# A hybrid decoder layer on eight cores: dilated units ordered by the parity of their queries, values two units behind the scores, quotients from PSUM, and first loads issued in the projections

## What was changed

It does six things.

1. The dilated units are taken as d4 0, d4 2, o16, h16 0, h16 1, d1 0 to 3, d4 1, d4 3. The first two have even queries only, the last two odd queries only. TensorE takes the values of unit n two units later (scores n+2, then values n-2; `LAG`). ES has 4 buffers, PD 6.
2. No copy to OD: Ln reads the denominators, and the quotient reads the numerators, from PSUM. The even half is shared and divided while the odd half is still being summed: ScalarE takes the even half in front of unit 1 of the next pair and the odd half in front of unit 3 (`SHARE`), VectorE in front of units 2 and 4 (`DIVIDE`). TensorE's values of unit 0 wait for the even quotients, those of unit 2 for the odd ones.
3. All products with the bias are VectorE's; GpSimd has none.
4. EB is loaded and exponentiated in four pieces, one per pair of heads. Keys and values of the first pairs are loaded in the projections, behind the last XT.
5. Sixteen `square` steps (slots 0 and 1) are moved to VectorE's blocks 5 to 8 of the projections, four each, on two buffers XNE; their loads stand on SyncE behind the XT loads of blocks 7 to 10. The first two XB loads are issued by GpSimd when six pairs of the dilated stage are done, and the first `choose` stands at the head of the forgetting stage.
6. Block 0 of the tail has three pairs of banks for y and other due times; every `rstd` but the last norm's has one operation less.

SBUF tiles are laid out anew so that these buffers don't overlap with what is in use.

```diff
 def dil_units():
-    return [("o16", 0)] + [("h16", u) for u in range(2)] + [("d4", r) for r in range(4)] + [("d1", k) for k in range(4)]
+    return ([("d4", 0), ("d4", 2), ("o16", 0)] + [("h16", u) for u in range(2)] + [("d1", k) for k in range(4)]
+            + [("d4", 1), ("d4", 3)])
...
         put(F + 2.0 * t, "wout", 0, t)
-        post(("post", 0, t, 0), F + 2.0 * t + 2.05, 0.6, 0.9)
-        pre(("pre", 0, t, 1), F + 2.0 * t + 3.8, 0.7, 2.0)
+        post(("post", 0, t, 0), W + 0.01, 0.66, 1.45)
+        pre(("pre", 0, t, 1), W + 2.25, 0.7, 2.85, 2.0)
...
-        put(end + 2.2 * t, "wxo", 0, t)
-        post(("post", 0, t, 1), end + 2.2 * t + 0.55, 0.6, 0.9)
-        pre(("pre", 0, t, 3), end + 2.2 * t + 2.3, 0.7, 2.0)
+        put(end + 0.5 * t, "wxo", 0, t)
+        key = ("post", 0, t, 1)
+        put(end + (0.5, 1.15, 1.8, 2.6)[t], "sq", key)
...
# sp_own
             for b in range(6, 12):
                 load_x(b)
+                if b >= 7 and b < 11:
+                    for q in range(4 * (b - 7), 4 * (b - 6)):
+                        if q >= 2:
+                            e.wait_ge(s_sqr, q - 1)
+                        e.dma_start(out=XNE[q % 2], in_=xns[q // 8][128 * (q % 8):128 * (q % 8) + 128, :]).then_inc(d_xe[q % 2], 16)
+
+            e.wait_ge(s_sqr, N_EARLY)
+            stored = len([n for n in STORED if n <= last0[9]])
+            for k in range(4):
+                e.wait_ge(d_est[k], 16 * ((stored - k + 3) // 4))
+                e.wait_ge(d_esv[k], 16 * 10)
+            load_keys(e, 0)
+            load_values(e, 0)
...
# dve_own
+            def square_early(q):
+                e.wait_ge(d_xe[q % 2], 16 * (q // 2 + 1))
+                e.scalar_tensor_tensor(out=XNE[q % 2], in0=XNE[q % 2], scalar=1.0, in1=XNE[q % 2], op0=ALU.mult,
+                                       op1=ALU.mult, accum_out=SS[q // 8][:, q % 8:q % 8 + 1]).then_inc(s_sqr, 1)
...
                 if b >= 8:
                     own_gates(b)
+                if 5 <= b < 9:
+                    for q in range(4 * (b - 5), 4 * (b - 4)):
+                        square_early(q)
...
# sp_dil
-            e.dma_start(out=EB, in_=dbias_d).then_inc(d_eb, 16)
-            load_keys(0)
-            load_values(0)
-            load_keys(1)
-            load_values(1)
+            for p in range(4):
+                e.dma_start(out=EB[:, 1280 * p:1280 * p + 1280], in_=dbias_d[:, 1280 * p:1280 * p + 1280]).then_inc(d_eb[p], 16)
+                if p == 0:
+                    load_keys(e, 1)
+            load_values(e, 1)
...
# pe_dil, weighted(n)
-                    if k >= 1:
-                        e.wait_ge(s_dod, 4 * k)
-                mult_done(e, n)
+                if k >= 1 and n % 11 in (0, 2):
+                    e.wait_ge(s_dot, 2 * k - 1 + (n % 11 == 2))
+                e.wait_ge(s_dmv, n + 1)
...
-            for n in range(N_DU):
+            for n in range(N_DU + LAG):
                 if n + 2 < N_DU:
                     scores(n + 2)
-                weighted(n)
+                if n >= LAG:
+                    weighted(n - LAG)
+
+        SHARE = {12: 0, 14: 1}
+        DIVIDE = {13: 0, 15: 1}
...
# act_dil
+            def share(k, par):
+                m = 2 * k + par
+                e.wait_ge(s_dp, 11 * k + (11 if par else 9))
+                if m >= 2:
+                    e.wait_ge(s_dot, m - 1)
+                for h in range(2):
+                    ins = e.activation(out=RCD[par][64 * h:64 * h + 64, :], in_=PSB[4 + 2 * h + par][64 - 64 * h:128 - 64 * h, :],
+                                       func=AF.Ln)
+                ins.then_inc(s_dln, 1)
+                e.wait_ge(s_dln, m + 1)
+                e.activation(out=RCD[par], in_=RCD[par], func=AF.Exp, scale=-1.0).then_inc(s_drc, 1)
...
# dve_dil
-            def emptied(k):
-                e.wait_ge(s_dp, 11 * (k + 1))
...
+            def divided(k, par):
                 X, p = PAIRS[k]
+                e.wait_ge(s_drc, 2 * k + par + 1)
+                for h in range(2):
+                    r = slice(64 * h, 64 * h + 64)
+                    ins = e.tensor_tensor(out=strided(DQ[r, p, CH * X:CH * (X + 1)], par, 2, 512), in0=PSB[4 + 2 * h + par][r, :],
+                                          in1=RCD[par][r, :], op=ALU.mult)
+                ins.then_inc(s_dot, 1)
...
# pool_dil
-            e.wait_ge(s_eb, 1)
-            for n in POOLED:
-                weigh(e, n, s_dmp)
+            e.wait_ge(s_dp, 66)
+            load_xb(e, 0)
+            load_xb(e, 1)
...
# dve_fox
             e.memset(RR[0], 0.0).then_inc(s_csv, 1)
-            for q in range(8):
-                square(q)
+            choose(0, 0)
             piece_out(FIRST[0])
...
-            for p in range(4):
+            for p in range(1, 4):
                 choose(0, p)
-            for q in range(8, 16):
-                square(q)
...
         def ybanks(tb, t):
-            lo = 2 * (t % 2) if tb == 0 else 4
+            lo = 2 * (t % 3) if tb == 0 else 4
```

More of the change, by code:

```diff
@@ L61, in put, with pre @@
         line.append((at, len(line), step))
-    def pre(key, at, gap, wait):
+    def pre(key, at, gap, wait, apply=None):
         put(at, "sq", key)
         put(at + gap, "rstd", key)
-        put(at + 1.2 * gap, "happly", key)
+        put(at + (apply or 1.2 * gap), "happly", key)
         put(at + wait, "htr", key)
@@ new lines, in bias_exp @@
+            def bias_exp(p):
+                e.wait_ge(d_eb[p], 16)
+                c = slice(1280 * p, 1280 * p + 1280)
+                e.activation(out=EB[:, c], in_=EB[:, c], func=AF.Exp).then_inc(s_eb, 1)
+            bias_exp(0)
+            for n in range(N_DU + 20):
+                for k, par in after(n, SHARE):
+                    if k < 8:
+                        share(k, par)
+                if n >= N_DU:
+                    continue
+                if n in (5, 16, 27):
+                    bias_exp(n // 11 + 1)
+                e.wait_ge(s_ds, n + 1)
+                if n >= 4:
+                    e.wait_ge(s_dmv, n - 3)
+                e.activation(out=ES[n % 4], in_=PSALL[:, 1024 * (n % 2):1024 * (n % 2) + 1024], func=AF.Exp).then_inc(s_de, 1)
```

235 lines of the change are left out of this document (101 added, 134 removed).

## What the kernel has to compute

```python
h = rmsnorm(x, g_mix_pre)
fq, fk, fv, fgate, dq, dk, dv = split(h @ w_in)
o_fox = forgetting_attention(...)      # causal; logits += c[t] - c[s], c = cumsum(log_sigmoid(fgate + b_f))
for window, dilation in ((128, 1), (512, 4), (2048, 16)):
    # query t attends to t - j*dilation, j = 0..window/dilation, with a T5 bias per distance
    outs, lses = dilated_branch(q, k, v, rel_bias, window, dilation)
o_dil = sum(softmax(lses) * outs)
x = x + rmsnorm(concat(o_fox, o_dil) @ w_out, g_mix_post)
x = x + rmsnorm(memory_cross_attention(rmsnorm(x, g_xattn_pre), rmsnorm(mem, g_mem)), g_xattn_post)
x = x + rmsnorm((silu(h @ w_gate) * (h @ w_up)) @ w_down, g_ffn_post)      # h = rmsnorm(x, g_ffn_pre)
```

## Where the time went without the edit

| what | us |
|---|---|
| three runs | 2875.21, 2876.53, 3038.3 |
| median | 2876.53 |
| the profiled execution | 2873.31 |
| its span (core 4, the slowest) | 2871.4 |
| spans of the eight cores | 2853.4 to 2871.4 |

### One profiled run, no edit

The page is one execution under the profiler, slowest core; times in us unless marked ns, Lnnn a source line. Parts: engine busy times, 40 slices in busy tenths (PEclk is TensorE's granted clock), DMA queues, the critical chain, the costliest instruction groups (busy, mean ns, idle before and its releaser), DMA issues.

```text
span 2871.4 us, 46477 instructions; the slowest of 8 cores (2853.4 to 2871.4 us)
## 1 busy us (share of the span) xinstructions
PE 2432.3 (85%) x15872; PEld 983.3 (34%) x16094; DVE 1109.3 (39%) x1533; ACT 1666.3 (58%) x2029; POOL 378.4 (13%) x426
## 2 busy tenths in 40 slices
PE   4889946554579999999999999998886499999997
PEld 1334434442223333333333333332333144444443
DVE  3551025554425545454433333322223333344422
ACT  2333334441468888888888888889875342333411
POOL 3430013232201111001111100000001111112111
PEclk8999966766789999999999999999998599999999
DMA  7851162205375544456554345301202034445464
GB/s 229 285 185 55 61 199 85 85 12 132 80 130 96 104 78 79 87 111 111 96 104 86 72 87 107 74 30 60 74 1 96 13 95 136 154 128 165 123 182 130
DMA packets 201169, 302.67 MB, mean 105 GB/s; under 512 B 58224, under 2 KB 109168, under 8 KB 200688
## 3 DMA queue, kind: packets, MB, share of 16 engines
q1 hardware_dynamic: 112512, 218.02, 24.7%
q0 software_dynamic: 70000, 61.74, 15.4%
q10 hardware_dynamic: 18432, 19.93, 2.0%
HBM read 324.68 MB, written 49.81 MB: 130 GB/s over the span
## 4 chain that ended last, share of the span: by engine, by line
PE 64%; ACT 11%; issue 8%; DMA 7%; DVE 7%; SPq 1%; POOL 1%; ACTq 0%; DVEq 0%; POOLq 0%
PE psall L1028 8%; PE psall L1009 8%; PE psall L1712 8%; PE psall L1005 7%; ACT P L1199 6%; PE psall L1068 6%; PE psall L1606 5%; PE psall L462 4%; PE psall L1079 4%; DMA XN<-xns 3%; PE psall L459 2%; PE psall L1658 2%; PE psall L752 2%; DMA DQ<-w_a 2%; PE psall L728 1%
## 5 line engine op out<-in xcount | busy, mean ns | idle before, releaser
L1199 ACT ACTIVATE P<-psall,RS 128x1024 bf16<-128x1024 f32 x960 | 1061.5, 1114 | 186.4 <-PE psall L1028 150.8
L1712 PE MATMUL psall<-HTf,WC 128*128 128x512 bf16 x1374 | 316.3, 383 | 3.3 <-ACT HTf L1782 1.3
L1068 PE MATMUL psall<-P,VW 128*64 128x512 bf16 x1920 | 299.1, 391 | 0.0
L1009 PE MATMUL psall<-WKV,XB 128*128 128x512 bf16 x902 | 238.6, 387 | 28.4 <-DVE KT L1295 11.0
L1005 PE MATMUL psall<-XB,WKV 128*128 128x512 bf16 x901 | 238.5, 387 | 24.0 <-DVEq L1273 10.4
L1028 PE MATMUL psall<-QAB,KT 64*128 64x512 bf16 x1024 | 199.9, 386 | 12.9 <-ACT P L1199 12.9
L1302 DVE TENSOR_TENSOR VW<-psall,VS 128x512 bf16<-128x512 f32 x120 | 83.0, 691 | 310.4 <-PE psall L1009 310.3
L1028 PE MATMUL psall<-QSEL,KT 64*128 64x512 bf16 x896 | 176.2, 390 | 28.7 <-ACT P L1199 25.4
L1712 PEld LDWEIGHTS psall<-HTf,WC 128*128 128x128 bf16 x1408 | 136.9, 99 | 167.9 <-issue 12.3
L1079 PE MATMUL psall<-P,WREP 128*32 128x512 bf16 x1920 | 192.0, 390 | 0.0
L1232 DVE SCALAR_TENSOR_TENSOR XN<-XN 128x1024 f32<-128x1024 f32 x120 | 146.2, 1219 | 96.6 <-DMA XN<-xns 96.4
(11 more groups left out here) (198 smaller groups left out, 2923.2 us busy)
## 6 DMA issues: line engine op xcount, KB each, us to landing
XN<-xns SPq DMA_DIRECT2D x120, 512.0 KB, 4.3
XB<-xTs POOLq DMA_DIRECT2D x15, 2048.0 KB, 21.5
XT<-xT SPq DMA_DIRECT2D x12, 2048.0 KB, 12.9
WC<-Wg_b SPq DMA_DIRECT2D x88, 256.0 KB, 2.7
WC<-Wu_b SPq DMA_DIRECT2D x88, 256.0 KB, 2.7
WC<-Wd_b SPq DMA_DIRECT2D x88, 256.0 KB, 2.7
DV_s<-ESV ACTq DMA_DIRECT2D x48, 192.0 KB, 5.5
X<-x_own SPq DMA_DIRECT2D x16, 512.0 KB, 6.0
```

Source lines behind the costliest of these rows:

```text
L1009: ins = e.matmul(ps, X_[:, kc, 128 * kt:128 * (kt + 1)], WKV[:, kc, 512:1024], start=(kc == 0), stop=(kc == 7))
L1068: e.matmul(O_ps[half][64 * h:64 * h + 64, c0:512], V[:, 128 * p + 64 * h:128 * p + 64 * h + 64], PR[n % NRING][:, 512 * h + c0:512 * h + 5 ...
L1199: e.activation(out=PR[n % NRING], in_=S2, func=AF.Exp, scale=RS[s % 2][:, kt:kt + 1]).then_inc(s_exp, 1)
L1712: ins = e.matmul(ps, WC[c % NWC][:, 128 * kc:128 * (kc + 1)], HT3[tb % 2][:, kc, :], start=(kc == 0), stop=(kc == 7))
```

## Timing with the edit

New time over old: 0.942, so faster.

| what | us |
|---|---|
| the changed kernel | 2711.86 (profiled), 2706.83 |
| ratio to the kernel before | 0.942, 95% interval 0.939 to 0.945 |
| span of the profiled run (core 4) | 2710.2, before 2871.4 |

The median of its four runs, 2797.75, includes two (2883.64 and 2919.11) in which the cores of one die showed a lower clock, which the ratio leaves out. A second measurement of the same kernel gave 0.943 (0.940 to 0.946).

What follows compares the result with a forecast made beforehand. The prediction took chains of waits in the dilated pairs, forgetting head and tail block 0, plus late XT loads, as the places that matter; 11 - 22 - 82 - 56 - 15 = -164 from 2873.3 gave 2709, median 2712, range 2680 to 2765.

Steps and rivals of the forecast that it cites:

- Projections, +11: Projections: XT(8) and XT(9) go out late behind early token loads; products of block 8 at 206.7 instead of 195.9.
- the range's +16: Projections: bad end of the +11 term, with each wait for tokens a third longer.
- Start, -22: Start of the dilated stage: values and keys already in SBUF, 8.4 us to first value product instead of 30.4.
- Pairs, -82: Dilated pairs: waits, copies and GpSimd's interference go; 22.5 us a pair, stage 179 us instead of 261.5.
- The full-level walk: Dilated pairs: engine steps through one pair with TensorE at full clock level; unit 8's values end at 19.6 us.
- the clock rival: Dilated pairs: waits at each boundary keep the clock down, 27.5 us a pair, 35 us back, total 2747; chance 0.15.
- Head, -56: Head of the forgetting stage: tokens' squares and XB already there; 35.2 us instead of 91.3.
- The third rival: Head of the forgetting stage: XB not there, GpSimd's queue slow beside busy VectorE; 23 and 12 us back, 2747; chance 0.07.
- Tail, -15: Block 0 of the tail: new step order saves 5 us up to the queries and 10.4 in later overlapping rounds.
- the rival on the losing side: Forgetting stage from 756 to 2188: its clock is cut, 222 us make the kernel 2% slower, near 2935; chance 0.02.

Runs made afterwards that it cites:

- keys_first: Changed kernel with keys of pairs 3 and 5 issued ahead of the values on SyncE; ratio 0.937 to the kernel before, pairs 160.2 us.
- xb_late: Changed kernel with the first two XB loads issued at the start of the forgetting stage, not after six dilated pairs; ratio 0.951 to the kernel before.
- pooled: Changed kernel with every third product with the bias on GpSimd again; ratio 0.943 to the kernel before, pairs 182.5 us.

## Looking back

### Why the prediction was right, and where it was right by luck

The total was 2712 and came out at 2707 to 2712. Step by step, by core 4 as the prediction counts:

- **Projections, +11**: +10.4, products of block 8 at 206.28 (forecast 207). The steps hold: loads behind tokens behind squares. A square took 6.72 us once, not 1.23, beside GpSimd's squares (177.74, 176.36), but XT(8) left 4 us earlier than forecast and XT(9), forecast near 184, at 186.1. Over all cores the cost is 14 to 20 us by the two measurements; the range's +16 was the better guide.
- **Start, -22**: -18.6. EB's quarter was mis-sized, 5.7 us from issue to its exp instead of 4.5. A term was left out: the slack itself. The first product ends near 391.1, but the scores of units 3 and 4 now stand ahead of the first values, which start at 393.55; without slack this column is 12.9 us instead of 15.1.
- **Pairs, -82**: -82.7, and this is the step that failed, twice. The period was to be 22.5 us; undisturbed it is 19.8. And two waits for keys of 10.5 us each were not listed. From the end of unit 8's values in the first pair (406.0) to the same point in the last (566.5) the sum had 7 x 22.5 = 157.5 us; the trace has 160.6, of which 21.1 are waits. Before it the stage took 12.4 us instead of 15, behind it 5.9 instead of 6.5. The errors cancel: that the term came out within 1 us is luck.
  The period: I took half-level products as a sum of longer products (26.7 us a pair) and chose the middle. Both levels are there (values at 1.04 us at 412.23, at 1.89 at 432.01, a granted clock of 0.82), but at the boundary TensorE waits for exps in any case, and a longer product mostly fills that wait: behind the short one it still waits 0.97 us (414.24), behind the long one 0.19 (434.09). A boundary wholly at half level cost at most 3.5 us (keys_first). The full-level walk had the values of unit 0 start at 6.3 and those of unit 2 at 11.3, and so they do (412.23 and 417.25, from 405.95); its 19.6 was the period to take, and the clock rival (27.5) is dead.
  The waits: the prediction walked TensorE, VectorE and ScalarE through a pair, and never SyncE. Keys stood behind values in its queue before as well, and no row of before waits for keys once the pairs have begun: a pair took 33.7 us there. At 20 us a pair the queue is late. The term could have been taken from the kernel before, where the same loads hold the queue for 10.4 us.
  What the gain is made of: with the keys in time, slack is worth 38 us of 101 (261.0 to 160.2; 22 with late keys). The other 62 us (261.0 to 198.7) come without slack, from the order of the units, the quotients from PSUM and the products on VectorE together. No run takes these three apart, so which of them ended the waits for products is open. Beside two units of slack, the move of the products to VectorE is worth 0.6 to 2.5 us; I had counted it among the causes.
- **Head, -56**: -60.9. Third exp 30.4 us behind the last quotient, forecast 35.2: from the gates to the first scores (599.86) it took 26.3 us, where I had counted 29.3 and one more for `choose`. The third rival is dead too: no row waits for XB. Its loads landed in 23.3 us (median of the two) beside a busy VectorE, and in 24.6 us in xb_late, where they went out with the pairs done. By the Trainium skill, "SBUF — State Buffer", section "Who interferes with whom", little was to be lost, and the trace agrees.
- **Tail, -15**: -12.0. Up to the queries 3.9 gained (forecast 5), from the cross-attention's output on 9.9 (forecast 10.4), but between them 23.2 us instead of 21.3, where I had said that nothing changes; the cause of that is open.
- **Long stage**: clock 1.00 over 500 us, slots as long as before; the rival on the losing side is dead. Slots gave back 3.4 us on core 4, nearly all in the stretch of the weight copies (110.0 us, before 106.8). The mean of the cores gives nothing back: its column fell by 15.1 us.

10.4 - 18.6 - 82.7 - 60.9 - 12.0 + 3.4 - 0.8 (behind block 0) = -161.2, the difference of the spans. Against the forecast of -164 the single misses are -0.6, +3.4, -0.7, -4.9, +3.0, +3.4 and -0.8: outside the pairs too, part of the agreement is misses of opposite sign.

### What to carry to other kernels

When a stage gets shorter, walk its load queue again with the new period: a wait in front of one load holds everything behind it, and the time that a queue needs to issue strided loads counts like work. The loads' issues can be timed in the kernel before. A right total is no proof of its terms; compare each term with its rows, and measure the stages on all cores, since one core's stage can stand 10 us from the mean. Slack in front of the consumer was worth 38 us here, most of it at the boundaries between pairs, and with it in place moving products from one engine to another was worth 0.6 to 2.5 us: it hid the cost of a shared port.

### What the runs showed of the hardware

- Issuing is not free: the seven strided loads of values kept SyncE's queue 12 us, one of them alone 6.44 us (436.49), while the keys behind them were ready to go. The share of one load is not its own: in the kernel before, with another order of the seven, the same load took 1.26 us (463.43) and all seven 10.4.
- VectorE beside GpSimd: eight norms took 11.7 us beside GpSimd's squares and 4.90 without them; a fused square 6.72 instead of 1.22; a product up to 2.78 instead of 1.22 (pooled).
- 8.5 MB of casting copies issued in one slot, beside that slot's tokens and XB, cost TensorE waits of 22 us; the same copies in even portions cost none there.
